# Encoder block with 32 streamed experts: h keeps its tile through the experts, and the weight ring has 20 places in place of 22

### Which function is being tuned?

```python
def hierarchical_moe(v, ...):                       # 4 groups x 8 experts, width 256
    t = v.reshape(-1, dm)
    grp_p, grp_idx = lax.top_k(softmax(t @ grp_w + grp_b), 1)
    top_w, top_idx = lax.top_k(softmax(logits_of(grp_idx)), 2)      # top 2 in the group
    combine = one_hot(grp_idx) * (grp_p * exp_comb)
    out = 0
    for g in range(4):
        hg = silu(einsum('td,edf->tef', t, w_gate[g])) * einsum('td,edf->tef', t, w_up[g])
        out = out + einsum('tef,efd->td', hg * combine[:, g, :, None], w_down[g])
    return out

h = x
u = rmsnorm(h, g_mix)
z = u @ w_in
h = h + concatenate([pool_mixer(z[..., :512]), ssm_mixer(z[..., 512:])], -1) @ w_out
h = h + hierarchical_moe(rmsnorm(h, g_ffn), ...)
gate = sigmoid(rmsnorm(h, g_ple) @ ple_gate_w + ple_gate_b)
h = h + gate * (p @ ple_proj_w)
return rmsnorm(h, g_final)
```

### Which lines change?

`h` is no longer stored, used for weights or loaded back. The ring has 20 places, `ut`'s being numbers 18 and 19. The three pieces that the overflow loop (for experts with more than 64 tokens) loads move within `ring` from place 3 to place 6.

```diff
-NPIECE = 22
+NPIECE = 20
...
             i = SPOT[p]
             return ((ring, i * PIECE) if i < 12 else (big, (i - 12) * PIECE) if i < 16 else
-                    (zbuf, (i - 16) * PIECE) if i < 18 else (h, (i - 18) * PIECE) if i < 20 else (ut, (i - 20) * PIECE))
+                    (zbuf, (i - 16) * PIECE) if i < 18 else (ut, (i - 18) * PIECE))
...
-        O_SLOT = 3 * PIECE
+        O_SLOT = 6 * PIECE
...
             sp.wait_ge(wo0_ps, 2 * NT)
-            for p in (12, 13, 20):
+            for p in (12, 13, 18):
                 weights(sp, p)
             sp.wait_ge(cat_done, NB)
             for p in range(6, 12):
                 weights(sp, p)
             sp.wait_ge(wo1_ps, 2 * NT)
-            for p in (14, 15, 21):
-                weights(sp, p)
-            sp.wait_ge(turned_ps, KC + 1 + NT)
-            sp.wait_ge(h_stored, 16 * NT)
-            sp.wait_ge(v_done, NT)
-            for p in (18, 19):
+            for p in (14, 15, 19):
                 weights(sp, p)
             sp.wait_ge(v_stored, 16 * NT)
             sp.wait_ge(xT_ps, 2)
...
-            sp.wait_ge(gu_ps, NE - 5)
-            sp.dma_start(at(h, ALL, 0, [[DM, NT], [1, DM]]),
-                         dr(h_d, 0, [[DM, P], [P * DM, NT], [1, DM]])).then_inc(h_back, 16)
             sp.wait_ge(gu_ps, NE - 1)
             load_gate(0, 0, 4, ld_wple)
...
                 dve.wait_ge(ld_pairs[t], 16)
-                if t == 0:
-                    dve.wait_ge(h_back, 16)
...
             for t in range(NT):
-                pool.wait_ge(h_done, 2 * (t + 1))
-                pool.dma_start(dr(h_d, t * P * DM, [[DM, P], [1, DM]]), at(h, ALL, t * DM, [[1, DM]])
-                               ).then_inc(h_stored, 16)
                 pool.wait_ge(v_done, t + 1)
```

More of the change, by code:

```diff
@@ L225, in build @@
         v_d = scratch("v_d", [T, DM])
-        h_d = scratch("h_d", [T, DM])
         tbl_d = scratch("tbl_d", [T * NE, 1], I32)
@@ L237, in build @@
         down_ready = [sem(f"down_ready{k}") for k in range(LOADS)]
-        h_stored, h_back = sem("h_stored"), sem("h_back")
         half_in, x1_done = sem("half_in"), sem("x1_done")
```

### What did one profiled run look like?

One profiled execution on the slowest core, in us unless ns is written; L12 is line 12 of the kernel. 1 busy time (PEld: TensorE's weight loads), 2 busy tenths in 40 slices (PEclk: granted clock), 3 DMA queues, 4 the chain that ended last, 5 costly groups with the idle time before them and its releaser, 6 DMA issues.

```text
span 525.3 us, 7242 instructions
## 1 busy us (share of the span) xinstructions
PE 476.9 (91%) x2723; PEld 269.1 (51%) x2723; DVE 238.8 (45%) x676; ACT 162.6 (31%) x262; POOL 159.8 (30%) x144
## 2 busy tenths in 40 slices
PE   0999999999999998989999999778999997599993
PEld 0655776634854477645555555444454453244441
DVE  2799998999233358622222222112111111564534
ACT  5634434456442344111111111021212112114464
POOL 1059999954100111212322222211212011003360
PEclk9999999999999999989999999899999999799998
DMA  8784300499289956999999999999999996960012
GB/s 296 138 194 90 72 0 1 151 136 209 106 362 424 412 241 260 398 417 388 421 419 415 418 412 416 420 418 420 421 418 421 418 405 241 360 281 1 0 80 80
DMA packets 57195, 146.83 MB, mean 279 GB/s; under 512 B 27722, under 2 KB 32870, under 8 KB 44360
## 3 DMA queue, kind: packets, MB, share of 16 engines
q1 hardware_dynamic: 50856, 133.92, 68.8%
q0 software_dynamic: 5904, 12.41, 6.1%
q10 hardware_dynamic: 400, 0.04, 0.1%
HBM read 138.17 MB, written 16.29 MB: 294 GB/s over the span
## 4 chain that ended last, share of the span: by engine, by line
PE 70%; DMA 22%; DVE 3%; ACT 2%; issue 1%; SPq 0%; ACTq 0%; POOLq 0%; DVEq 0%; POOL 0%
PE bank L1564 63%; DMA ring<-in_exp_w_up_dram 12%; DMA h<-in_exp_w_up_dram 6%; DMA moe<-v_d,gidx_all 2%; PE bank L1903 2%; PE bank L1649 1%; DMA ring<-in_ssm_a_im_dram 1%; DMA pairs_d<-moe,sidx_all 1%; PE bank L1587 1%; DMA big<-pairs_d 1%; PE bank L1922 1%; PE bank L2017 1%; ACT moe L529 1%; PE bank L1793 1%; DVE h L1320 1%
## 5 line engine op out<-in xcount | busy, mean ns | idle before, releaser
L1564 PE MATMUL bank<-ring,moe 128*64 128x256 f32 (+3 forms) x976 | 128.2, 388 | 3.3 <-DMA ring<-in_exp_w_up_dram 3.3
L1564 PEld LDWEIGHTS bank<-ring,moe 128*64 128x64 f32 (+1 forms) x976 | 76.6, 146 | 37.6 <-issue 14.0
L1491 POOL DMA_INDIRECT pairs_d<-moe,sidx_all x32 | 31.9, 998 | 167.3 <-ACT moe L529 119.8
L848 DVE TENSOR_TENSOR vrow<-moe,bank 64x128 f32<-64x128 f32 x64 | 18.6, 291 | 120.3 <-ACT moe L752 119.2
L1564 PE MATMUL bank<-ring,ut 128*128 128x512 f32 x128 | 57.2, 606 | 0.9 <-DVE ut L848 0.9
L1564 PE MATMUL bank<-big,ut 128*128 128x512 f32 x128 | 56.6, 595 | 1.1 <-ACT ut L674 1.1
L1564 PE MATMUL bank<-ut,big 128*128 128x512 f32 x128 | 57.3, 596 | 0.2 <-ACT ut L541 0.2
L752 ACT ACTIVATE moe<-bank 64x256 f32<-64x256 f32 x32 | 12.1, 377 | 141.2 <-PE bank L1564 141.2
L529 ACT ACTIVATE moe<-bank 128x512 f32<-128x512 f32 x56 | 32.5, 598 | 64.7 <-PE bank L1564 54.2
L1564 PE MATMUL bank<-big,moe 128*64 128x256 f32 (+1 forms) x264 | 43.5, 435 | 3.9 <-DMA zbuf<-in_exp_w_up_dram 3.1
L848 DVE TENSOR_TENSOR ring<-ring,bank 128x64 f32<-128x64 f32 (+1 forms) x142 | 39.5, 278 | 2.8
(11 more groups left out here) (185 smaller groups left out, 586.0 us busy)
## 6 DMA issues: line engine op xcount, KB each, us to landing
ring<-in_exp_w_up_dram SPq DMA_DIRECT2D x19, 1024.0 KB, 25.9
ring<-in_exp_w_down_dram SPq DMA_DIRECT2D x18, 1024.0 KB, 24.8
ring<-in_exp_w_gate_dram SPq DMA_DIRECT2D x17, 1024.0 KB, 20.4
big<-in_exp_w_gate_dram SPq DMA_DIRECT2D x7, 1024.0 KB, 18.0
big<-in_exp_w_down_dram SPq DMA_DIRECT2D x7, 1024.0 KB, 29.7
big<-in_exp_w_up_dram SPq DMA_DIRECT2D x6, 1024.0 KB, 18.3
big<-in_w_in_dram SPq DMA_DIRECT2D x2, 2048.0 KB, 11.9
ut<-in_exp_w_gate_dram SPq DMA_DIRECT2D x4, 1024.0 KB, 21.2
```

Source lines behind the costliest of these rows:

```text
L848: return dve.tensor_tensor(o, a, b, op)
L1491: pool.indirect_dma_start(pairs, bass.IndirectOffsetOnAxis(ap=index, axis=0), at(moe, ALL, M_Y + k * 512, [[1, 512]]), None, bounds_check= ...
L1564: return pe.matmul(o, a, b, start=start, stop=stop, skip_group_check=loose)
```

### What were the times without the change?

| | before |
|---|---|
| time, median of 3 runs | 527.42 us |
| profiled execution, its own time | 527.02 us |
| its span in the profile | 525.3 us |
| TensorE matmul busy | 476.9 us (91%) |
| VectorE, ScalarE, GpSimd busy | 238.8, 162.6, 159.8 us |
| moved by DMA | 146.83 MB |
| HBM read, written | 138.17 MB, 16.29 MB |
| chain that ended last | PE 70%, DMA 22%, DVE 3%, ACT 2% |

### What happened to the run time?

Change in run time: +0.45%.

The changed kernel takes 531.37 us (median of 20 runs, 528.65 to 533.69) against 528.64 us of the kernel before in the same series (median of 20, 525.8 to 531.91). The ratio is 1.0045 with a 95% interval of 1.0028 to 1.0062: 2.4 us slower by that ratio (the two medians lie 2.7 us apart), under the half per cent. The profiled execution after has a span of 528.7 us and a granted clock of 0.981 (before 525.3 us and 0.984).

The account below looks back on a forecast made before the run. The prediction took the experts' stretch as bound by weight bytes and time with no piece asked for. Plus 3 us for two places fewer, minus 3 for h's missing load, gave 527.6 us, between 524.0 and 531.5 us.

Parts of the forecast that it names:

- What binds the stretch: Experts' weight stream, 210 to 433 us: bound by bytes and time with no piece asked for, transfers at 388 to 424 GB/s.
- The idle time: Weight stream around 207.5 to 213.1 us and before the next places come free: 3 to 5 us of loading fall later.
- What of it reaches expert 30: After the last weight wait: 25 us of pieces against some 24 of matmuls, all but about 1 us arrives, plus 2 to 4.
- What the missing load gives back: Tail behind the last weights: without h's 2 MiB load, scatter and pairs together give back 2 to 4 us.
- The store of h, early and off the path: Store of h before the experts' weight stream: removing it was given no gain, as it lies off the path.
- The pairs: Transfer before the combine: 4.91 us, twice what 1 MiB takes alone, being queued behind 1 MiB of gate weights.
- The sum: Whole kernel: plus 3, minus 3, everything behind the combine stays; 527.6 us, within 0.5% with chance 0.5.
- the way that the prediction gave to 532 us: Idle stretch costs the whole 5 us, scatter and pairs keep their times; slower by over 0.5% was given 0.28.
- The first gather: On the chain at the experts' start: may be quicker in a thinner stream, but paid for in the stream that follows.

### Why the change costs 2.4 us, and where the prediction was right or wrong

**The main cause.** Two places fewer in the weight ring leave the DMA engines without a request for 5.4 us more between 200 and 242 us (busy share 0.83 of 42 us, 0.96 before; with h's store put back it is 5.0 us more), just before a stretch of 190 us in which they never pause (417 GB/s in both kernels). TensorE's last wait for a weight piece moved from 413.61 to 418.73 us. With the 20 places, but h still stored and loaded, the kernel took 534.07 us, 1.11% more than before (0.67 to 1.55%): the places cost more than the changed kernel loses in all. With 22 pieces loaded ahead and h's two places given up once their first pieces were used, it took 528.17 us, ratio 1.0011 (0.9987 to 1.0035): so it is the loading ahead that counts, not the length of the ring later.

**What binds the stretch: right.** The prediction took the experts as bound by bytes and by the time in which no piece is asked for. Asking for two pieces about 3 us later, with everything else as before, gave a ratio of 1.0037 (1.0015 to 1.0059). The bound is a narrow one: in the traces of two changed kernels, with the places alone and with neither store nor load of h, TensorE waited for no piece after 369 us and took 16.3 us for a pair of experts, against 16.8 to 17.3 us where it waits for the transfers. One reading was off: the rates from 210 to 433 us are 388 to 421 GB/s; the 424 belongs to an earlier slice. On the size of that bound, the Trainium skill, "DMA: Bandwidth & Descriptors", in the section on where 436 GB/s comes from, puts the port ceiling of the fabric at 435 GB/s and HBM's limit for one core at about 358 GB/s, half of what a stack gives its two cores, and says that for transfers from HBM the second binds. By the second figure, an estimate, the stretch would be a sixth longer. The trace does not agree with it where one core works alone: it holds 417 GB/s over 194 us, nearer to the first figure.

**The idle time: the direction right, the size just under what was measured, and the place partly wrong.** Forecast 3 to 5 us of loading pushed back; measured 5.4. The prediction took the three pieces asked for at 199.81 us as done by 207.5, with the engines idle behind them in both kernels. They were busy until 210 us in both (share 1.01 before and 0.95 after from 207 to 210 us): it counted only the pieces, and stores are issued beside them (of `h` at 200.80 us, in the kernel before alone, and of `v` at 205.2 us in both). The new idle time lies from 210 to 214 us (share 0.27 against 0.96) and in smaller parts at 214 to 219 us (0.82 against 1.00) and 230 to 242 us (0.81 and 0.74, against 1.02 and 0.90).

**What of it reaches expert 30: the step that failed.** The prediction said that all but about 1 us would arrive, since 10 pieces (25 us) stood against 24 us of matmuls behind the last wait, and made it plus 2 to 4 us. All of it arrived: the last wait ended 5.1 us later, and so did the start of expert 30's down product (441.07 against 435.96 us). That slack stands behind the wait and leaves the wait where it is. As TensorE waits for a piece in the pairs of experts before it (waits that end at 367.94, 384.82, 401.95 and 418.73 us), the whole schedule, wait and matmuls, moves with the transfers. It also counted the pieces alone: in the trace of the changed kernel a pair of experts takes 16.8 to 17.3 us where its six pieces alone would take 15.1 at 2.51 us each (1.05 MB at 418 GB/s); the gather and the scatters of each pair share the engines.

**What the missing load gives back: direction right, size just under the low edge.** Forecast 2 to 4 us from scatter and pairs together; measured 1.7 us. With nothing but the load taken away, the kernel took 526.31 us against 528.48, ratio 0.9963 (0.9941 to 0.9984), and the way from expert 30's down product to the combine went from 15.35 to 13.59 us. The gain is the scatter's, 5.90 to 3.98 us. This is in line with the Trainium skill, "DMA: Bandwidth & Descriptors", section on queues, rings and completion order: each engine takes turns between the queues that have work, a packet at a time, so a scatter in GpSimd's queue is slowed by a load in SyncE's.

**The store of h, early and off the path: not tested by itself.** SyncE's queue waited 9.2 us for it in the kernel before, but the engines were mostly busy meanwhile (share 0.85 from 200 to 207 us and 1.01 from 207 to 210 us). With store and load both taken away the kernel took 528.3 us, ratio 0.9992 (0.9966 to 1.0019), yet h's pieces were then asked for 5 us earlier as well, so the store's own part stays open.

**The pairs: wrong.** The prediction held the 4.91 us of the first pairs for twice what 1 MiB takes, owed to gate weights ahead of it in the queue. In the changed kernel h's load is gone, the gate weights ahead were asked for at 438.75 us and the pairs at 449.62, with the DMA engines nearly idle just before (share 0.14 from 446 to 449.6 us), and the pairs still took 5.08 us. The Trainium skill, "DMA: Bandwidth & Descriptors", in the section on the anatomy of one DMA, has a fixed part of about 2.0 us beside bytes over 436 GB/s, fitted for GpSimd's path, while the pairs go through SyncE's; that would be an estimate of 4.4 us for 1.05 MB. The three traces without the load show 5.08, 5.37 and 5.09 us, and those with it 4.77 to 5.40 us, so the transfers ahead of the pairs were not what made them slow.

**The sum.** Forecast plus 3, minus 3, so 527.6 us and most likely no difference over half a per cent. The traces have plus 5.1, minus 1.7, and the timed runs plus 2.4 us. Both terms came out on the slow side of the forecast, so that the net stayed within half a per cent is in part luck. The measured 531.37 us lies 0.13 us under the upper end of the range, and 1.2 us of it is not the change's: the kernel before took 528.64 us in that series, not 527.42. Of the way that the prediction gave to 532 us, the first half came true (the idle stretch cost the whole 5 us) and the second did not (the scatter did get shorter). The net falls within half a per cent because a part of the cost is given back, not because the two are equal; they aren't. The first gather was to be quicker at most, and the traces don't show it: it took 8.62 us, 8.05 before (8.56 with the places alone; 8.05 to 8.39 in the four kernels with 22 places and the store of h).

### What carries over to other kernels?

Where a stream of transfers runs without a pause later on and its consumer waits for it, a microsecond without a request ahead of it comes out at the end, so a place is worth what it lets you load ahead in the gap (here 2.5 us for each MiB), and may be given up once the stream is full, as far as one kernel here shows (ratio 1.0011, 0.9987 to 1.0035). Slack of the consumer behind its last wait does not shorten that delay. A reload at the tail can be cheap: here its 2 MiB cost 1.7 to 2 us, less than the 5.1 us that the two places bought. And a small copy's time is not split into "its bytes" and "the queue" before it has been seen with nothing ahead of it.

### What did the runs show of the hardware that was not expected?

1 MiB of pairs took 5.08 us to land with nothing ahead of it in its queue (further requests followed 0.4 us behind it, and whether they lengthen it isn't shown), while in a full stream each further MiB costs 2.51 us. A scatter of one expert's rows took 3.98 to 4.12 us in the three kernels without the load of h and 5.87 to 6.07 us in the four with it. And in one trace a late gather and a low clock reached the weight transfers: where TensorE waited 2.34 us for it (0.49 before) and then ran at the granted clock 0.50 from 230 to 236 us (0.81 before), its 40 matmuls took 7.94 and not 6.83 us, the next places came free 3.5 us later, and the DMA share of the following 6 us was 0.39 and not 0.90. That the wait brings the lower clock isn't shown: waits of 0.70 and 0.83 us were followed by a clock of 1.00, and one of 1.00 us by 0.72.
